# A decoder step of 1032 tokens on eight cores: smaller first transfers, residual adds on VectorE, spaced page gathers, 340 columns in the last token block

## The chip, the cores and the metric

The kernel runs on the 8 cores of one Trainium2 chip, cores 0 to 3 on one die and 4 to 7 on the other. Each core executes the same program on its own data. The metric is the device time in microseconds of the slowest core. The engines are called by their short names: PE is TensorE (its matmuls; PEld its weight loads), DVE is VectorE, ACT is ScalarE, POOL is GpSimd, SP is SyncE, which issues most transfers. psum names the accumulators in which matmuls end.

## The reference

One layer of a decoder is applied to a prompt of 1024 tokens and to 8 sample sequences of 4 tokens. Each core works on the prompt's 1024 rows and on one sample sequence of 4, together 1028 live tokens.

```python
def _rmsnorm(x, g):
    y = xf * lax.rsqrt(jnp.mean(xf * xf, axis=-1, keepdims=True) + NORM_EPS)
    return y * g

def _swiglu(x, wg, wu, wd):
    return (jax.nn.silu(x @ wg) * (x @ wu)) @ wd

def _layer(x, pemb, cos, sin, shift0, wkv0, attend, lw):
    f = _swiglu(_rmsnorm(h, lw["ffn1_pre_g"]), lw["ffn1_wg"], lw["ffn1_wu"], lw["ffn1_wd"])
    h = h + 0.5 * _rmsnorm(f, lw["ffn1_post_g"])
    u = _rmsnorm(h, lw["mix_pre_g"])
    c_q, c_kv, k_pe, rw, gates = jnp.split(u @ lw["w_in"], IN_SPLITS, axis=-1)
    ...
    o_lat = attend(q_lat, q_pe, c_kv, k_pe)          # causal for the prompt, paged for a sample
    ...
    h = h + _rmsnorm(mix @ lw["w_out"], lw["mix_post_g"])
    f = _swiglu(_rmsnorm(h, lw["ffn2_pre_g"]), lw["ffn2_wg"], lw["ffn2_wu"], lw["ffn2_wd"])
    h = h + 0.5 * _rmsnorm(f, lw["ffn2_post_g"])
    ...
```

D_MODEL is 1024, FFN_DIM 2816, IN_DIM some 4500; the sample attention reads 64 pages of 128 rows from a paged cache by a table of page numbers. All in float32.

## The kernel before, in words

**Tiling.** Tokens are padded to T = 1032 columns, in NTB = 3 blocks of TB = 344; LIVE = 1028 of them hold data, so the last block has 340 live columns. Model width is KC = 8 chunks of P = 128 rows. Every wide product is made exact to float32 by splitting both operands into a high and a low part; `mm3` (lines 99 to 101) then issues three matmuls (high by high, low by high, high by low) for one chunk and one block. ACT makes a high part by a copy to the rounded type, DVE the low part by subtracting it: lines 172 and 178 for the activations u (u_hi, u_lo), 721 and 725 for a weight tile (w_hi, w_lo).

**FFN 1** (`ffn_phase`, 11 steps and the prologue) comes first. A step has four up units (gate, up, gate, up; 72 matmuls each: 8 chunks by 3 blocks by 3) and two down units (24 output tiles of 6 matmuls), whose tiles DVE adds into x (line 906). Raw weights go through a ring of three slots of 512 KB, loaded by SP; unit (s, u) stands in slot u % 3, and its w_hi and w_lo in the slot of the same number. So unit (0, 3) and unit (1, 0) share slot 0, and the split of (1, 0) waits until the matmuls of (0, 3) are done.

**Its start** (`first_units`). Units 0 and 1 run chunk by chunk as x arrives: SP loads the first weight tile, x chunk 0, eight constants, the second weight tile, then x chunks 1 to 7. PE issues per chunk 9 matmuls of unit 0 and 9 of unit 1, and behind them the norm's sums of squares of that chunk (`pe_sum`, line 137: ones times squares, which ACT makes at line 132 in two buffers). From the sums ACT takes a root (line 143), DVE a reciprocal (148), PE spreads it over the partitions (156), ACT copies it out (n_rb, line 162), and DVE applies it to the gate of unit 0 (848), which frees that psum for unit 2.

**The handover** (`class Handover`) turns the end of FFN 1 into the input of the combined projection, tile by tile in 24 tiles (block, chunk): after the last down tiles, DVE scales x by the post-norm (line 289, `dve_scale`), POOL adds the old x (line 296, `pool_add`), ACT makes u_hi and the squares (302), DVE makes u_lo (309), and PE runs that chunk of the next projection. The old x comes back in 12 loads of 344 KB by SP (`sp_load`, line 224) into a ring of three pairs; load p waits until pair p - 3 has been added.

**Prompt attention** runs eight heads; per head DVE masks the scores (1470) and reduces them, ACT takes the exponential (1499, semaphore `exped`), PE turns the probabilities and multiplies, and DVE writes the last tokens (1482). Beside it POOL issues 16 indirect gathers of the sample's cache pages (`pool_pages`, lines 1378 and 1381; four groups of four, 0.59 MB each, 9.44 MB together), which the sample attention behind it uses. Nothing but the row numbers holds them back.

**Order.** All is written by hand, each engine's program a list with semaphore waits; no planner.

Of the kernel before, what the change touches and what calls it, by code (L numbers as in the profile page):

```python
# [14 lines left out]
P = 128  # L15
# [166 lines left out]
class Handover:  # L182
# [223 lines left out]
class InputTail:  # L406
# [163 lines left out]
    def pe_unit(self, pe, n, after_chunk):  # L570
        self.units.ready(pe, n)
        for b in range(NTB):
            pe.wait_ge(self.unit_out, 2 * b + n - 1 if n < 4 else n + 3)
            for c in range(KC):
                mm = self.units.mm(pe, self.ps[n % 2][:, b, 0:TB], n, c, self.hand.u_hi, self.hand.u_lo, token_block(b))
                after_chunk(b, c)
# [11 lines left out]
def ffn_phase(nc, env, name, constants, x, g_col, wgu, wd, buf, x_src, then):  # L588
# [4 lines left out]
    with Phase(nc) as ctx:  # L593
# [68 lines left out]

        def slot_free(eng, s, u):

            if s == NS and u == 4:
# [11 lines left out]
        constants_in = sem("constants_in")  # L677
        block = ctx.enter_context(nc.Block())

        def constants_here(eng):  # L680
            eng.wait_ge(constants_in, 16 * len(constants))
# [5 lines left out]
        def _(sp):  # L687
# [29 lines left out]
        def split_hi(act, s, u):  # L717
# [3 lines left out]
            act.activation(w_hi[:, slot, :], raw[:, slot, :], ACT.Copy).then_inc(hi_done, 1)  # L721

        def split_lo(dve, s, u):
            dve.wait_ge(hi_done, nth(s, u))
            dve.tensor_tensor(w_lo[:, u % 3, :], raw[:, u % 3, :], w_hi[:, u % 3, :],  # L725
                              ALU.subtract).then_inc(lo_done, 1)
# [13 lines left out]
        def _(act):  # L740
            split_hi(act, 0, 0)
            constants_here(act)
            for c in range(KC):
                x_in(act, c)
                act_hi(act, x, g_col, u_hi, c, u_hi_ready)
                if c == 0:
                    split_hi(act, 0, 1)
                norm.act_square(act, x, c)
            split_hi(act, 0, 2)
# [76 lines left out]
        def _(dve):  # L826
            split_lo(dve, 0, 0)
            constants_here(dve)
            for c in range(KC):
                x_in(dve, c)  # L830
                dve_lo(dve, x, g_col, u_hi, u_lo, c, u_hi_ready, u_lo_ready)
                if c == 0:
                    split_lo(dve, 0, 1)
            split_lo(dve, 0, 2)
# [64 lines left out]
            def add_tile(s, sv, n):  # L899
                dve.wait_ge(down_tile, (s - 1) * 24 + (n + 1))  # L900
                d, t = out_tile(s, n)
                a = x[:, d, t]
                if sv == 1:
                    dve.tensor_copy(a, ps_d[:, n % 2, 0:TB]).then_inc(added, 1)
                else:
                    dve.tensor_tensor(a, a, ps_d[:, n % 2, 0:TB], ALU.add).then_inc(added, 1)  # L906

            def handover(s, sv):
                hand.dve_gain(dve)
                for q in range(hand.POS):  # L910
# [6 lines left out]
                    if 15 <= q < 23:  # L917
                        hand.dve_scale(dve, q - 15)
                hand.dve_lo(dve, 0)
# [74 lines left out]
        def _(pool):  # L994
            for m in range(hand.POS):
                hand.pool_add(pool, m)
# [3 lines left out]
        def _(pe):  # L1000
            def first_units():

                for c in range(KC):
                    pe.wait_ge(u_lo_ready, c + 1)
                    if c == KC - 1:
                        norm.pe_sum(pe, ps_d[:, 1, :], c)
                    for u, ps in enumerate((ps_g, ps_u)):
                        if c == 0:
                            pe.wait_ge(lo_done, u + 1)
                        w = slice(c * P, (c + 1) * P)  # L1010
                        for b in range(NTB):
                            mm = mm3(pe, ps[:, b, 0:TB], w_hi[:, u, w], w_lo[:, u, w], u_hi[:, c, token_block(b)],
                                     u_lo[:, c, token_block(b)], c == 0, c == KC - 1)
                        if c == KC - 1:
                            mm.then_inc(up_done, 1)
                            norm.pe_spread(pe, nbanks, ((0, 1), (2,))[u])
# [2286 lines left out]
```

## Time and profile before

| | |
|---|---|
| time, median of 3 runs | 1727.53 us (1722.59 to 1736.95) |
| profiled execution | 1718.9 us, its span 1716.9 us (core 2, the slowest) |
| spans of the cores 0 to 7 | 1709.2, 1710.2, 1716.9, 1714.7, 1712.6, 1705.0, 1699.2, 1705.1 us |
| busy, core 2 | PE 1588.0 us (92%), DVE 670.7 (39%), ACT 390.0 (23%), POOL 103.9 (6%) |
| wide matmuls of `mm3` | 5616: six groups of 672 and three of 528 |
| FFN 1 | from the start to about 790 us |
| handover | about 780 to 825 us |
| prompt attention | about 1010 to 1066 us |

How to read it: times count from the first instruction of the core. PE's clock has two levels, 2.4 GHz and 1.2 GHz, and PEclk or "granted clock" is the share of the upper one that a stretch got: 1.00 is all upper, 0.5 would be all lower. "idle before <- X" names what ended the wait; "remote" is a release that the trace can't tie to an instruction of this core. Matmuls are pipelined, so the distance between two starts says what one costs, not its duration.

### The profile page before, as it was taken

The numbers are of one execution on the slowest core, as the hardware profiler recorded it, in microseconds if no ns is written. First come the engines' busy times: TensorE is split into PE (matmuls) and PEld (weight loads), VectorE is DVE, ScalarE is ACT, GpSimd is POOL, SyncE is SP. The second block draws the span as 40 slices with busy tenths as digits, with TensorE's granted clock in tenths as the row PEclk, the third lists the DMA queues.
The fourth block names the chain that finished last, engine by engine and source line by source line (L and its number), as shares of the span: only waits on it lengthen the run. The fifth ranks groups of instructions, "written<-read, shape, count | busy, mean of one in ns | idle before, by whom it ended". The sixth has DMA issues, their size and how long they took to land. (4 is left out here: it accounts for less than half of the span.)

```text
span 1716.9 us, 37507 instructions; the slowest of 8 cores (1699.2 to 1716.9 us)
## 1 busy us (share of the span) xinstructions
PE 1588.0 (92%) x17050; PEld 1464.4 (85%) x17050; DVE 670.7 (39%) x1166; ACT 390.0 (23%) x693; POOL 103.9 (6%) x110
## 2 busy tenths in 40 slices
PE   7999999999999999999999988957898999879996
PEld 5899999999999999987999746636777777679995
DVE  3334525434345245368522332544443445230003
ACT  5211111111111111126310133442323222120012
POOL 0000000000000000005200112221001101000000
PEclk9999999999999999999999997956667769899997
DMA  4211111102111111122223425340111100166980
GB/s 153 74 38 38 50 62 38 48 27 74 37 37 53 59 38 50 48 88 74 69 93 102 141 59 192 90 154 25 40 40 40 40 28 28 46 213 217 290 278 14
DMA packets 60142, 140.92 MB, mean 82 GB/s; under 512 B 14728, under 2 KB 29232, under 8 KB 59696
## 3 DMA queue, kind: packets, MB, share of 16 engines
q1 hardware_dynamic: 57680, 129.09, 23.7%
q0 software_dynamic: 2304, 9.44, 1.7%
q8 instruction: 135, 2.21, 0.6%
q14 instruction: 23, 0.19, 0.0%
HBM read 131.85 MB, written 6.64 MB: 81 GB/s over the span
## 5 line engine op out<-in xcount | busy, mean ns | idle before, releaser
L99 PE MATMUL f_psg<-f_u_hi,f_w_hi 128*128 128x344 f32 x672 | 220.2, 328 | 19.4 <-DVE f_u_lo L178 12.1
L99 PE MATMUL f_psu<-f_u_hi,f_w_hi 128*128 128x344 f32 x672 | 216.5, 322 | 0.0
L100 PE MATMUL f_psg<-f_u_lo,f_w_hi 128*128 128x344 f32 x672 | 216.2, 322 | 0.0
L101 PE MATMUL f_psg<-f_u_hi,f_w_lo 128*128 128x344 f32 x672 | 216.2, 322 | 0.0
L100 PE MATMUL f_psu<-f_u_lo,f_w_hi 128*128 128x344 f32 x672 | 216.0, 321 | 0.0
L101 PE MATMUL f_psu<-f_u_hi,f_w_lo 128*128 128x344 f32 x672 | 215.9, 321 | 0.0
L99 PE MATMUL f_psd<-f_hid_hi,f_w_hi 128*128 128x344 f32 x528 | 171.1, 324 | 2.2 <-DVE f_w_lo L737 1.5
L100 PE MATMUL f_psd<-f_hid_lo,f_w_hi 128*128 128x344 f32 x528 | 169.2, 321 | 0.0
L101 PE MATMUL f_psd<-f_hid_hi,f_w_lo 128*128 128x344 f32 x528 | 169.2, 320 | 0.0
L721 ACT ACTIVATE f_w_hi<-f_raw 128x1024 fp32r<-128x1024 f32 x65 | 67.6, 1054 | 395.8 <-PE f_psg L101 146.1
L99 PEld LDWEIGHTS f_psg<-f_u_hi,f_w_hi 128*128 128x128 f32 x672 | 127.4, 190 | 29.3 <-issue 14.8
L906 DVE TENSOR_TENSOR c_x<-c_x,f_psd 128x344 f32<-128x344 f32 x240 | 122.8, 512 | 63.8 <-PE f_psd L101 63.2
L725 DVE TENSOR_TENSOR f_w_lo<-f_raw,f_w_hi 128x1024 fp32r<-128x1024 f32 x55 | 66.5, 1224 | 178.7 <-ACT f_w_hi L721 178.7
L100 PEld LDWEIGHTS f_psg<-f_u_lo,f_w_hi 128*128 128x128 f32 x672 | 127.5, 190 | 0.5
L99 PEld LDWEIGHTS f_psu<-f_u_hi,f_w_hi 128*128 128x128 f32 x672 | 127.3, 189 | 0.5 <-issue 0.5
L101 PEld LDWEIGHTS f_psg<-f_u_hi,f_w_lo 128*128 128x128 f32 x672 | 127.6, 190 | 0.0
L101 PEld LDWEIGHTS f_psu<-f_u_hi,f_w_lo 128*128 128x128 f32 x672 | 127.5, 190 | 0.0
L100 PEld LDWEIGHTS f_psu<-f_u_lo,f_w_hi 128*128 128x128 f32 x672 | 127.4, 190 | 0.0
L99 PEld LDWEIGHTS f_psd<-f_hid_hi,f_w_hi 128*128 128x128 f32 x528 | 99.3, 188 | 6.7 <-DVE c_x L906 2.2
L100 PEld LDWEIGHTS f_psd<-f_hid_lo,f_w_hi 128*128 128x128 f32 x528 | 99.5, 189 | 0.2
L101 PEld LDWEIGHTS f_psd<-f_hid_hi,f_w_lo 128*128 128x128 f32 x528 | 99.3, 188 | 0.0
L2943 PE MATMUL tl_psw<-tl_u,ws_raw 128*128 128x132 f32 x704 | 84.4, 279 | 2.8 <-DVE tl_u L3050 2.8
(403 smaller groups left out, 2220.9 us busy)
## 6 DMA issues: line engine op xcount, KB each, us to landing
ws_raw<-in_tail_units SPq DMA_DIRECT2D x92, 512.0 KB, 5.2
f_raw<-in_ffn_gu SPq DMA_DIRECT2D x44, 512.0 KB, 5.3
f_raw<-in_ffn_d SPq DMA_DIRECT2D x22, 512.0 KB, 3.8
ws_raw<-in_w_in_units SPq DMA_DIRECT2D x16, 512.0 KB, 10.0
f_raw<-in_w_in_units SPq DMA_DIRECT2D x12, 512.0 KB, 4.1
proj<-c_x SPq DMA_DIRECT2D x9, 516.0 KB, 2.9
c_x<-in_x SPq DMA_DIRECT2D x8, 516.0 KB, 9.9
c_old<-in_x SPq DMA_DIRECT2D x12, 344.0 KB, 3.1
```

Source lines behind the costliest of these rows:

```text
L99: pe.matmul(out, w_hi, x_hi, start=start, stop=False)
L100: pe.matmul(out, w_hi, x_lo, start=False, stop=False)
L101: return pe.matmul(out, w_lo, x_hi, start=False, stop=stop)
L721: act.activation(w_hi[:, slot, :], raw[:, slot, :], ACT.Copy).then_inc(hi_done, 1)
L725: dve.tensor_tensor(w_lo[:, u % 3, :], raw[:, u % 3, :], w_hi[:, u % 3, :], ALU.subtract).then_inc(lo_done, 1)
L906: dve.tensor_tensor(a, a, ps_d[:, n % 2, 0:TB], ALU.add).then_inc(added, 1)
L2943: mm = pe.matmul(ps_w[:, 2 * (n % 2) + a, 0:W], stream.block(unit, c), u[:, c, :], start=c == 0, stop=c == KC - 1)
```

## The change

1. **The start.** x chunk 0 is loaded as block 0 and the rest; of units 0 and 1 the first 256 weight columns (chunks 0 and 1) are transfers of their own. Issues are divided between SP and ACT's queue. The constants but the gains and the ones come after x chunk 3. Each small piece is split into high and low by itself. Three float32 matmuls of 512 columns on a tile of ones stand ahead of everything on PE, and a one-column activation ahead on ACT. The sums of squares come after their chunk for chunks 0 to 3, those of 4 and 5 after chunk 4 and those of 6 and 7 after chunk 5; the three spreads stand after unit 1 instead of between the halves of units 0 and 1's last chunk. The weight split of unit (0, 2) moves up behind chunk 5.
2. **Slot 3.** The split parts of unit (0, 3) go to a fourth slot, so the split of (1, 0) no longer waits for (0, 3)'s matmuls but for those of (0, 0).
3. **The handover.** The 24 residual adds go from POOL to DVE, each behind the scale and the low part of its turn.
4. **The gathers.** Group g (1 to 3) waits for the exponential of head 2g - 1.
5. **340 columns.** All wide matmuls of the last token block, and DVE's adds of down tiles, take 340 columns; a memset zeroes the pad in two psum tiles.

```diff
+def live(t):
+    return slice(t.start, min(t.stop, LIVE))
...
-    def pool_add(self, pool, m):
+    def dve_add(self, dve, m):
         d, t = self.place(m)
-        pool.wait_ge(self.old_in[m // 2 % 3], 16 * (m // 6 + 1))
-        pool.wait_ge(self.scaled, m + 1)
-        pool.tensor_tensor(self.x[:, d, t], self.x[:, d, t], self.old[:, m // 2 % 3, m % 2, :], ALU.add)\
+        dve.wait_ge(self.old_in[m // 2 % 3], 16 * (m // 6 + 1))
+        dve.wait_ge(self.scaled, m + 1)
+        dve.tensor_tensor(self.x[:, d, t], self.x[:, d, t], self.old[:, m // 2 % 3, m % 2, :], ALU.add)\
             .then_inc(self.old_added, 1)
...
+        def w_slot(s, u):
+            return 3 if (s, u) == (0, 3) else slot_of(s, u)
+
         def slot_free(eng, s, u):
 
-            if s == NS and u == 4:
+            if (s, u) in ((0, 3), (1, 0)):
+                wait(eng, up_done, s)
+            elif s == NS and u == 4:
                 wait(eng, up_done, s * 4)
...
-            load(0, 0)
-            for c in range(KC):
+            def load_x(c):
                 sp.dma_start(x[:, c, :], x_src[:, c, :]).then_inc(x_loaded[c], 16)
-                if c == 0:
-                    for dst, src in constants:
-                        sp.dma_start(dst, src).then_inc(constants_in, 16)
-                    load(0, 1)
...
+            sp.dma_start(x[:, 0, token_block(0)], x_src[:, 0, token_block(0)]).then_inc(x0_in, 16)
+            sp.dma_start(raw[:, 1, w_first], wgu[1][:, w_first]).then_inc(w0_in[1], 16)
+            load_x(1)
+            load_rest(0)
+            load_rest(1)
+            sp.dma_start(*constants[1]).then_inc(ones_in, 16)
+            load_x(2)
+            load_x(3)
+            for dst, src in constants[2:]:
+                sp.dma_start(dst, src).then_inc(constants_in, 16)
+            for c in range(4, KC):
+                load_x(c)
...
+            act.dma_start(*constants[0]).then_inc(gains_in, 16)
+            act.dma_start(raw[:, 0, w_first], wgu[0][:, w_first]).then_inc(w0_in[0], 16)
+            act.dma_start(x[:, 0, TB:], x_src[:, 0, TB:]).then_inc(x_loaded[0], 16)
...
                 for m in range(8, 30):
                     if m < 24:
                         hand.dve_scale(dve, m)
                     hand.dve_lo(dve, m - 6)
+                    if m < 24:
+                        hand.dve_add(dve, m)
...
+                sums_after = {0: (0,), 1: (1,), 2: (2,), 3: (3,), 4: (4, 5), 5: (6, 7), 6: (), 7: ()}
...
+            pe.wait_ge(pads_zeroed, 2)
+            pe.wait_ge(warm_in, 1)
+            for _ in range(3):
+                pe.matmul(ps_d[:, 0, :], ones_wide[:, 0:P], ones_wide, start=True, stop=True)
...
-    def pool_pages(self, pool):
+    def pool_pages(self, pool, exped):
 
         for g in range(self.NG):
+            if g:
+                pool.wait_ge(exped, 2 * g)
             pool.tensor_tensor(self.holder[:, g:g + 1], self.env.ones[0:1, 0:1], self.env.ones[0:1, 0:1], ALU.mult)
```

ACT's program at the start, before: f_w_hi are weight parts, f_u_hi activation parts, n_sq squares.

```order
L721 ACTIVATE f_w_hi<-f_raw 128x1024 [waits f1_loaded0]
L172 ACTIVATE f_u_hi<-c_x,c_gains 128x1032 [waits f1_x_loaded0,f1_constants_in]
L721 ACTIVATE f_w_hi<-f_raw 128x1024 [waits f1_loaded1]
L132 ACTIVATE n_sq<-c_x 128x1032
L172 ACTIVATE f_u_hi<-c_x,c_gains 128x1032 [waits f1_x_loaded1]
L132 ACTIVATE n_sq<-c_x 128x1032
```

The same place now:

```order
L773 ACTIVATE f_u_hi<-c_x,c_gains 128x344 [waits f1_x0_in,f1_gains_in]
L777 ACTIVATE f_w_hi<-f_raw 128x256 [waits f1_w0_in0]
L773 ACTIVATE f_u_hi<-c_x,c_gains 128x344 [waits f1_x_loaded0]
L773 ACTIVATE f_u_hi<-c_x,c_gains 128x344
L777 ACTIVATE f_w_hi<-f_raw 128x256 [waits f1_w0_in1]
L180 ACTIVATE f_u_hi<-c_x,c_gains 128x1032 [waits f1_x_loaded1]
L777 ACTIVATE f_w_hi<-f_raw 128x768 [waits f1_loaded0]
L777 ACTIVATE f_w_hi<-f_raw 128x768 [waits f1_loaded1]
L132 ACTIVATE n_sq<-c_x 128x1032 x2
```

The squares of chunk 0, which stood behind the second weight split, stand behind the remainders of both weight tiles and chunk 1's high part.

DVE's program in the handover, before: c_x is x, f_psd the psum of the down tiles.

```order
L906 TENSOR_TENSOR c_x<-c_x,f_psd 128x344
L309 SCALAR_TENSOR_TENSOR f_u_lo<-c_x,c_gains,f_u_hi 128x344 x2
L289 SCALAR_TENSOR_TENSOR c_x<-c_x,f1h_gain,n_rb 128x344
L309 SCALAR_TENSOR_TENSOR f_u_lo<-c_x,c_gains,f_u_hi 128x344
L289 SCALAR_TENSOR_TENSOR c_x<-c_x,f1h_gain,n_rb 128x344
```

The same place now (lines 289 and 309 have become 297 and 317; 304 is the residual add):

```order
L986 TENSOR_TENSOR c_x<-c_x,f_psd 128x340
L304 TENSOR_TENSOR c_x<-c_x,c_old 128x344
L317 SCALAR_TENSOR_TENSOR f_u_lo<-c_x,c_gains,f_u_hi 128x344 x2
L297 SCALAR_TENSOR_TENSOR c_x<-c_x,f1h_gain,n_rb 128x344
L317 SCALAR_TENSOR_TENSOR f_u_lo<-c_x,c_gains,f_u_hi 128x344
L304 TENSOR_TENSOR c_x<-c_x,c_old 128x344
L297 SCALAR_TENSOR_TENSOR c_x<-c_x,f1h_gain,n_rb 128x344
```

One operation more per tile stands in DVE's queue, the one that POOL had.

## Rows read from the trace of the kernel before

**Rows 1.** The page: span, and two of the nine groups of wide matmuls.

```profile
span 1716.9 us, 37507 instructions; the slowest of 8 cores (1699.2 to 1716.9 us)
...
L99 PE MATMUL f_psg<-f_u_hi,f_w_hi 128*128 128x344 f32 x672 | 220.2, 328 | 19.4 <-DVE f_u_lo L178 12.1
...
L99 PE MATMUL f_psd<-f_hid_hi,f_w_hi 128*128 128x344 f32 x528 | 171.1, 324 | 2.2 <-DVE f_w_lo L737 1.5
```

**Rows 2.** Spans and clocks of single cores.

```profile
core 2: 1716.9 us, clock 0.914
...
core 4: 1712.6 us, clock 0.908
```

**Rows 3.** Stretches of core 2: busy (count) by engine, PEclk, DMA share, GB/s.

```profile
12.11:17.12 5.01, 5.01 (x17) 5.01 (x18) 2.71 (x3) 3.76 (x4) 0.00 (x0) 1.00 0.98 309
17.12:43.05 25.93, 25.93 (x167) 19.67 (x166) 9.58 (x8) 14.43 (x14) 0.00 (x0) 1.00 0.26 93
...
200.00:700.00 500.00, 500.00 (x3171) 499.05 (x3170) 215.70 (x335) 74.09 (x72) 0.00 (x0) 1.00 0.14 48
```

**Rows 4.** ACT's timeline at the start: start, duration, operation, idle before.

```profile
4.38 1.06 ACT L721 ACTIVATE f_w_hi<-f_raw 128x1024 fp32r<-128x1024 f32 x1 [2.35 <-DMA f_raw<-in_ffn_gu]
9.41 1.15 ACT L172 ACTIVATE f_u_hi<-c_x,c_gains 128x1032 fp32r<-128x1032 f32 x1 [3.98 <-DMA c_g_kv<-in_g_kv]
...
45.31 0.81 ACT L162 ACTIVATE n_rb<-f_psd 128x344 f32<-128x344 f32 x2 [3.26 <-PE f_psd L156]
```

**Rows 5.** PE's timeline, 40 to 80 us, same columns.

```profile
40.09 1.36 PE L137 MATMUL f_psd<-n_sq,c_ones 128*32 128x344 f32 x12
...
44.43 0.85 PE L156 MATMUL f_psd<-n_rs,c_ones 1*128 1x344 f32 x4 [1.38 <-DVE n_rs L148]
...
49.08 0.42 PE L99 MATMUL f_psg<-f_u_hi,f_w_hi 128*128 128x344 f32 x1
...
74.47 0.42 PE L99 MATMUL f_psg<-f_u_hi,f_w_hi 128*128 128x344 f32 x1 [2.47 <-DVE f_w_lo L725]
...
76.08 0.49 PE L99 MATMUL f_psg<-f_u_hi,f_w_hi 128*128 128x344 f32 x1
...
79.23 0.36 PE L101 MATMUL f_psg<-f_u_hi,f_w_lo 128*128 128x344 f32 x1
```

**Rows 6.** Core 4: PE's timeline, start of unit 2.

```profile
46.31 0.43 PE L99 MATMUL f_psg<-f_u_hi,f_w_hi 128*128 128x344 f32 x1
```

**Rows 7.** DVE's timeline in the handover, same columns.

```profile
792.37 0.51 DVE L906 TENSOR_TENSOR c_x<-c_x,f_psd 128x344 f32<-128x344 f32 x1 [0.22 <-PE f_psd L101]
792.80 1.27 DVE L309 SCALAR_TENSOR_TENSOR f_u_lo<-c_x,c_gains,f_u_hi 128x344 fp32r<-128x344 f32 x2
794.00 0.57 DVE L289 SCALAR_TENSOR_TENSOR c_x<-c_x,f1h_gain,n_rb 128x344 f32<-128x344 f32 x1
794.49 0.57 DVE L309 SCALAR_TENSOR_TENSOR f_u_lo<-c_x,c_gains,f_u_hi 128x344 fp32r<-128x344 f32 x1
794.97 1.24 DVE L289 SCALAR_TENSOR_TENSOR c_x<-c_x,f1h_gain,n_rb 128x344 f32<-128x344 f32 x1
796.14 0.56 DVE L309 SCALAR_TENSOR_TENSOR f_u_lo<-c_x,c_gains,f_u_hi 128x344 fp32r<-128x344 f32 x1
...
822.89 3.18 DVE L309 SCALAR_TENSOR_TENSOR f_u_lo<-c_x,c_gains,f_u_hi 128x344 fp32r<-128x344 f32 x5
```

**Rows 8.** The handover: POOL's timeline, PE's waits, loads of the old x.

```profile
794.71 1.13 POOL L296 TENSOR_TENSOR c_x<-c_x,c_old 128x344 f32<-128x344 f32 x1 [1.49 <-DVE c_x L289]
...
PE f_psg L99 <- DVE f_u_lo L309: 4.6, 5, 1.5
...
DMA to landing us min/median/max: 2.9/3.1/6.5
```

**Rows 9.** Waits of DVE (core 2) and the gathers in 1015 to 1070 us.

```profile
DVE pa_masked_s L1470 <- remote: 12.9, 1, 12.9
...
sp_pages<-in_cache,sp_rows_at POOLq DMA_INDIRECT x16, 12.9
```

More of the change, by code:

```diff
@@ L167, in token_block, with live_width @@
     return slice(b * TB, (b + 1) * TB)
+def live(t):
+    return slice(t.start, min(t.stop, LIVE))
+def live_width(t):
+    return live(t).stop - t.start
 def act_hi(act, x, g, hi, c, hi_ready):
@@ L740, in _, with x0_hi_block, first_hi @@
         def _(act):
-            split_hi(act, 0, 0)
-            constants_here(act)
-            for c in range(KC):
+            def x0_hi_block(b):
+                act.activation(u_hi[:, 0, token_block(b)], x[:, 0, token_block(b)], ACT.Copy, scale=g_col[:, 0:1])\
+                    .then_inc(x0_hi if b < NTB - 1 else u_hi_ready, 1)
+            def first_hi(u, cols, done):
+                act.activation(w_hi[:, u, cols], raw[:, u, cols], ACT.Copy).then_inc(done, 1)
+            act.dma_start(*constants[0]).then_inc(gains_in, 16)
+            act.dma_start(raw[:, 0, w_first], wgu[0][:, w_first]).then_inc(w0_in[0], 16)
+            act.dma_start(x[:, 0, TB:], x_src[:, 0, TB:]).then_inc(x_loaded[0], 16)
+            act.wait_ge(warm_in, 1)
+            act.activation(buf.sd[:, 0:1], ones_wide[:, 0:1], ACT.Copy)
+            act.wait_ge(gains_in, 16)
+            act.wait_ge(x0_in, 16)
+            x0_hi_block(0)
+            act.wait_ge(w0_in[0], 16)
+            first_hi(0, w_first, w0_hi)
+            x_in(act, 0)
+            x0_hi_block(1)
+            x0_hi_block(2)
+            act.wait_ge(w0_in[1], 16)
+            first_hi(1, w_first, w0_hi)
+            x_in(act, 1)
+            act_hi(act, x, g_col, u_hi, 1, u_hi_ready)
+            for u in range(2):
+                act.wait_ge(loaded[u], 16)
+                first_hi(u, w_rest, hi_done)
+            norm.act_square(act, x, 0)
+            norm.act_square(act, x, 1)
+            for c in range(2, KC):
                 x_in(act, c)
                 act_hi(act, x, g_col, u_hi, c, u_hi_ready)
-                if c == 0:
-                    split_hi(act, 0, 1)
                 norm.act_square(act, x, c)
-            split_hi(act, 0, 2)
+                if c == 5:
+                    split_hi(act, 0, 2)
+            constants_here(act)
             norm.act_root(act, ps_d[:, 1, :])
@@ L826, in _, with x0_lo_block, first_lo @@
         def _(dve):
-            split_lo(dve, 0, 0)
-            constants_here(dve)
[L829 to L834, printed above, removed]
+            def x0_lo_block(b):
+                if b < NTB - 1:
+                    dve.wait_ge(x0_hi, b + 1)
+                else:
+                    dve.wait_ge(u_hi_ready, 1)
+                t = token_block(b)
+                dve.scalar_tensor_tensor(out=u_lo[:, 0, t], in0=x[:, 0, t], scalar=g_col[:, 0:1], in1=u_hi[:, 0, t],
+                                         op0=ALU.mult, op1=ALU.subtract).then_inc(x0_lo if b < NTB - 1 else u_lo_ready, 1)
+            def first_lo(u, cols, split, done):
+                dve.wait_ge(split, u + 1)
+                dve.tensor_tensor(w_lo[:, u, cols], raw[:, u, cols], w_hi[:, u, cols], ALU.subtract).then_inc(done, 1)
+            for ps in (ps_g, ps_u):
+                dve.memset(ps[:, NTB - 1, LIVE - (NTB - 1) * TB:TB], 0.0).then_inc(pads_zeroed, 1)
+            dve.memset(ones_wide, 1.0).then_inc(warm_in, 1)
+            dve.wait_ge(gains_in, 16)
+            x0_lo_block(0)
+            first_lo(0, w_first, w0_hi, w0_lo)
+            x0_lo_block(1)
+            x0_lo_block(2)
+            first_lo(1, w_first, w0_hi, w0_lo)
+            dve_lo(dve, x, g_col, u_hi, u_lo, 1, u_hi_ready, u_lo_ready)
+            first_lo(0, w_rest, hi_done, lo_done)
+            first_lo(1, w_rest, hi_done, lo_done)
+            for c in range(2, KC):
+                dve_lo(dve, x, g_col, u_hi, u_lo, c, u_hi_ready, u_lo_ready)
+                if c == 5:
+                    split_lo(dve, 0, 2)
+            constants_here(dve)
             norm.dve_reciprocal(dve)
@@ L1011, in first_units @@
                         for b in range(NTB):
-                            mm = mm3(pe, ps[:, b, 0:TB], w_hi[:, u, w], w_lo[:, u, w], u_hi[:, c, token_block(b)],
-                                     u_lo[:, c, token_block(b)], c == 0, c == KC - 1)
+                            if (c, u) == (0, 0) and b < NTB - 1:
+                                pe.wait_ge(x0_lo, b + 1)
+                            elif (c, u) == (0, 0):
+                                pe.wait_ge(u_lo_ready, 1)
+                            t = live(token_block(b))
+                            mm = mm3(pe, ps[:, b, 0:live_width(t)], w_hi[:, u, w], w_lo[:, u, w], u_hi[:, c, t],
+                                     u_lo[:, c, t], c == 0, c == KC - 1)
                         if c == KC - 1:
                             mm.then_inc(up_done, 1)
-                            norm.pe_spread(pe, nbanks, ((0, 1), (2,))[u])
-                    if c < KC - 1:
-                        norm.pe_sum(pe, ps_d[:, 1, :], c)
+                    if c == 0:
+                        pe.wait_ge(ones_in, 16)
+                    for done in sums_after[c]:
+                        norm.pe_sum(pe, ps_d[:, 1, :], done)
+                norm.pe_spread(pe, nbanks)
             def up_unit(s, u):
@@ L1489, in _ @@
             sample.pool_prepare(pool)
-            sample.pool_pages(pool)
+            sample.pool_pages(pool, exped)
         @block.scalar
```

58 lines of the change are left out of this document (34 added, 24 removed).

## The prediction

> **What bounds the kernel now.** I read the page first: PE is busy 1588.0 of 1716.9 us, and the nine groups of wide matmuls, six of 672 and three of 528, hold most of it [rows 1]. So what shortens the kernel either takes a gap out of PE's stream or makes its matmuls cheaper. Next the cores: the slowest is core 2 with 1716.9 us, but core 4 on the other die has 1712.6 [rows 2]; a gain has to reach both. Then the stretches: from 200 to 700 us PE never pauses, 500 us for 3171 records [rows 3], which is 0.158 us each; there DVE, ACT and the transfers are hidden completely, and only columns can help. The gaps lie at the ends of FFN 1: 12.1 us before the first matmul [rows 1], waits around 43 and 72 us [rows 5], the handover [rows 7, 8], and prompt attention [rows 9].
>
> **The start.** Before, ACT gets the first weights at 4.38 us and then waits 3.98 us for the last constant before chunk 0's high part at 9.41 [rows 4]; PE starts at 12.11. Its first 18 matmuls take 5.01 us [rows 3], 0.28 each, twice the later distance, so 1.2 GHz, though the profile grants 1.00 in that stretch. At the upper level 18 cost 18 x 0.157 = 2.83. From 17.12 to 43.05 come 117 wide matmuls (13 half chunks of 9) and 8 sums: 25.93 - 117 x 0.157 = 7.5, so 0.94 a sum and 3.77 a chunk. Two sums in a row take 1.36 [rows 5].
>
> After: the pieces that the second weight tile's remainder ends come to 2.1 MB. At 309 GB/s [rows 3] that is 6.8 us; 0.5 MB had landed by 4.38 [rows 4], so the transfers run from about 2.5 and this lands at about 9.3. Chunk 0 needs only 0.8 MB, so PE runs it (2.83) from about 6.5 to 9.4, at the upper level if the three leading matmuls raise the clock. Then it waits for the squares of chunk 0, which ACT now makes behind the remainder's split: 9.3 + 0.8 (three quarters of 1.06) + 1.05 = 11.1, a pause of some 1.7 us. With the sum chunk 1 starts at 12.0. Then 3 x 3.77, 2 x (2.83 + 1.36), 2 x 2.83: 37.4. All spreads follow unit 1, and PE can't begin unit 2 before n_rb and the gate are out: ACT's copy starts 0.9 us after the spread's start [rows 4, 5], DVE's gate behind it, 2.1 us together. Root and reciprocal, which cost PE 1.38 [rows 5], start 5 us earlier than PE's end and lie under chunks 6 and 7, table load included. Unit 2 starts at 39.5, where it started at 49.08 [rows 5] on core 2 and at 46.31 on core 4 [rows 6]: **9.6 us** and 6.8. Core 2's extra is a stretch at 1.2 GHz behind the 1.38 us gap, which core 4 didn't fall into. The two new pauses could start such a stretch, at 12 x (0.286 - 0.157) = 1.6 us each; I take none and keep 3.2 for the range.
>
> **Slot 3.** At 72 us PE waits 2.47 us for the weight's low part [rows 5]; it stood behind the matmuls of (0, 3), 11 us of PE work. Now only (0, 0) holds it, which ended some 30 us before, and the two splits (1.06 and 1.2) fit into idle ACT and DVE. The gap goes: **2.5 us**. On core 2, the matmuls from 76.08 to 79.23 are 0.286 apart [rows 5], another 1.6 that goes with the gap: 4.1 there, 2.5 elsewhere. If the split were late anyway, the 2.5 would stay; nothing in the queue says so.
>
> **340 columns.** A third of 5616 wide matmuls [rows 1], 1872, lose 4 columns. 344 columns at 2.4 GHz are 143 ns of the 157 measured, and at 1.2 GHz 287 of 286 [rows 5], so distance follows the columns: 1872 x 4 / 2.4 = **3.1 us**. Below it lies 0, if the weight loads set the pace: PEld is busy 499.05 of the same 500 us [rows 3]. I take 3.1, because the doubling of the distance at the lower level is that of the columns.
>
> The Trainium skill ("TensorE: Matmul & The Clock Gate", section "Back-to-back issue gap") says that in a stream of weight loads and matmuls both set the distance, and gives 81 ns at 128 columns and 131 at 512. That slope would make the edit worth an estimated 1.0 us. Here 344 columns already take 157 ns, above both, so the trace does not bear the figures out.
>
> **The handover.** DVE sits between scale and low part without a pause. A scale takes 0.57 when POOL is idle (794.00) and 1.24 (794.97) while POOL's 1.13 us add runs [rows 7, 8]: one tile is 794.49 to 796.14, 1.65 us. After the change it is scale 0.49, low part 0.49 (starts 794.00, 794.49, 794.97) and add 0.43 (792.37 to 792.80): 1.41. That is a gain of 0.24 on some 12 tiles, and a loss of 0.43 on the 4 that met no add; the diagonals, three of them also slowed, and the weight splits between stay. From the first low part at 792.80 to the eighteenth, some 30.6 us before (822.89 begins it [rows 7]), I get 27.8, with 0.4 from the scale loop ahead. PE waits for this 4.6 us in five pieces [rows 8], so DVE is what it follows: **3.2 us**. The bounds are 0 (an add that costs what POOL's interference did) and 6.2 (all 4.6 and the 1.6 of a low-clock stretch behind them). POOL's 24 adds hid nothing else. DVE now blocks when an old-x load is late: load p may start 5 tiles ahead, 5 x 1.41 - 0.43 = 6.6 us, and loads land in 3.1 (at most 6.5) [rows 8].
>
> **The gathers.** In prompt attention DVE stands 12.9 us on a remote release while 16 gathers are in flight, each 12.9 from issue to landing [rows 9]. The trace has such a wait on the four cores of die 0 and on none of die 1. The first two groups still go back to back, since head 1's exponential is done by the time the first is issued; the third moves little and the fourth by a few us, so the stall shortens, perhaps by half. For the end it counts nothing: core 4 has no such stall, and after the other edits it ends as late as core 2 (the sum below). I take **0**, with -12 and +5 as bounds where a die's state differs. The fourth group is used 30 us into the sample attention, so its later issue is covered; POOL has nothing else queued behind these waits but the end of the phase.
>
> **The sum.** Core 2: 9.6 + 4.1 + 3.1 + 3.2 = 20.0, span 1696.9. Core 4: 6.8 + 2.5 + 3.1 + 3.2 = 15.6, span 1697.0. The slowest gains 19.9; the profiled execution took 1718.9, so 1699. The median shown, 1727.53, is 0.5% above that execution; the same share gives **1708 us**.
>
> **Rivals.**
> 1. *The small gains fail.* Columns give nothing (-3.1) and the new pauses drop the clock (-3.2): gain 13.6, time 1714. For it: PEld's 499.05 of 500; the drop behind 1.38 us on core 2. Against: core 4 kept its clock. Within 1%.
> 2. *The stall wanders to die 1.* Core 4 then gets 12: gain 8, time 1719. For it: die 1 runs the same gathers. Against: fewer are in flight.
> 3. *Every spaced group brings its own stall.* If each of three waits stops DVE for 12.9 us as the one did [rows 9], 38.7 stand where 12.9 stood: 25.8 lost against 20.0 gained, 6 us slower, 1734; at 17 us each it is 19 slower, beyond 1%. It decides from a total of 33 us of such waits on the slowest core. For it: one burst of gathers did stop DVE for that long. Against: a later group finds an emptier queue.
> 4. *Old-x loads late on DVE.* At 10 us landing, 3.4 us per 5 tiles, 12 us in all: gain 8, 1719. The longest was 6.5 [rows 8].
> 5. *The stall goes and the disturbed executions with it.* If the 8.6 us between the median and the profiled execution are such stalls, the median gains up to 28: 1699.
>
> **How the numbers follow.** Forecast 0.51; rival 1 0.22; 2 0.08; 3 0.06; 4 0.04; 5 0.09. One per cent, about what a measurement of this kernel can tell from no change, is 17.3 us. The forecast's own range, 1703 to 1712, ends just beyond that limit, so 0.03 of it goes to "same". With rival 5, faster gets 0.57; rivals 1, 2 and 4, half of rival 3 and that piece give "same" 0.40; the other half of rival 3 is slower, 0.03. The range runs from a little below rival 5 to rivals 2 and 4, 1696 to 1720, and leaves out rival 3 and the far ends of the bounds.
>
> **What would show it.** Right: PE's first wide matmul near 6.5, unit 2 near 39.5, no wait at 72; distance 0.155 in the last block; scales of 0.57 throughout, and PE's wait for the low part under 2 us in the handover. Wrong: a pause at 9 us beyond 2, matmuls 0.28 apart behind it, old-x loads as DVE's releaser, remote waits in prompt attention on die 1, or a slowest core that was not slowed by any of these.

## The result, and the profile after

| | before | changed |
|---|---|---|
| time, median | 1729.0 us of 4 runs | 1702.36 us of 4 runs |
| profiled execution | 1718.9 us | 1700.09 us |
| span of the slowest core | 1716.9 us (core 2) | 1698.3 us (core 4) |

The ratio of the times is 0.9857, with a 95% interval of 0.9819 to 0.9895: 1.4% faster, some 25 us, where 20 were forecast. (One of the four runs, at 1787 us, had a die at a low clock and is left out of the ratio.) In a second comparison the same kernel had 0.985 [0.982, 0.9881].

The page's first line and the spans of single cores after, against [rows 1, 2].

```profile
span 1698.3 us, 37529 instructions; the slowest of 8 cores (1679.8 to 1698.3 us)
```

```profile
core 2: 1695.1 us, clock 0.916
core 3: 1687.0 us, clock 0.919
core 4: 1698.3 us, clock 0.913
```

Both cores of the sum end close to the forecast, 1695.1 and 1698.3 against 1696.9 and 1697.0. The stages say that this is not because its terms held. Each row is the difference of two marks read from PE's and DVE's starts, in us; unit (s, u) is up unit u of step s of FFN 1:

| stage | core 2 before | after | core 4 before | after | forecast gain (2 / 4) |
|---|---|---|---|---|---|
| to the start of unit (0, 2) | 49.08 | 44.60 | 46.31 | 45.07 | 9.6 / 6.8 |
| units (0, 2) and (0, 3), gap with it | 25.39 | 24.22 | 25.39 | 22.67 | 4.1 / 2.5 (part in the next row) |
| from there to the first scale of the handover | 706.38 | 701.60 | 704.79 | 701.65 | most of the 3.1 of columns |
| scale loop | 12.80 | 12.39 | 12.79 | 12.39 | 0.4 of 3.2 |
| from there to the next projection's third unit | 37.13 | 33.89 | 37.15 | 33.92 | 2.8 of 3.2 |
| ten more units | 116.78 | 116.34 | 116.78 | 116.34 | 0.4 of 3.1 |
| to the first masked scores | 69.24 | 71.66 | 68.73 | 70.12 | 0 |
| prompt attention, to the last tokens | 50.36 | 38.75 | 45.10 | 40.35 | 0 |
| the rest | 649.73 | 651.61 | 655.56 | 655.80 | 0 |
| all | 1716.89 | 1695.06 | 1712.61 | 1698.30 | 20.0 / 15.6 |

The start fell short by 5.1 and 5.6 us; prompt attention, priced at nothing, gave 11.6 and 4.8. The stretch to the first masked scores and the rest have no forecast gain, and came out 0.2 to 2.4 us longer; between the eight cores of one execution the way to the first masked scores differs by 5 us, so these differences are given to no edit.

**The start.** PE's timeline of core 4 after (start, duration, operation, idle before):

```profile
1.65 4.82 PE L1200 MATMUL f_psd<-n_rb 128*128 128x512 f32 x6 [1.65 <-DVE n_rb L900]
6.83 0.43 PE L99 MATMUL f_psg<-f_u_hi,f_w_hi 128*128 128x344 f32 x1 [0.36 <-DVE f_w_lo L896]
7.09 0.32 PE L100 MATMUL f_psg<-f_u_lo,f_w_hi 128*128 128x344 f32 x1
...
12.46 0.66 PE L99 MATMUL f_psg<-f_u_hi,f_w_hi 128*128 128x344 f32 x1 [4.89 <-DVE f_u_lo L891]
12.91 0.49 PE L100 MATMUL f_psg<-f_u_lo,f_w_hi 128*128 128x344 f32 x1
13.20 0.49 PE L101 MATMUL f_psg<-f_u_hi,f_w_lo 128*128 128x344 f32 x1
...
45.07 0.43 PE L99 MATMUL f_psg<-f_u_hi,f_w_hi 128*128 128x344 f32 x1
```

The first wide matmul comes at 6.83, as forecast (6.5). But after the three of block 0 PE stands 4.89 us, and then runs at 1.2 GHz again (starts 0.29 apart). ACT's timeline of the same core says for what:

```profile
5.90 0.42 ACT L777 ACTIVATE f_w_hi<-f_raw 128x256 fp32r<-128x256 f32 x1 [0.28 <-DMA f_raw<-in_ffn_gu]
11.21 1.05 ACT L773 ACTIVATE f_u_hi<-c_x,c_gains 128x344 fp32r<-128x344 f32 x2 [4.90 <-DMA c_x<-in_x]
```

The larger part of x chunk 0, on ACT's queue, landed at 11.2. From chunk 1 on the forecast holds: it starts at 17.26 instead of 12.0, and from there to unit (0, 2) PE takes 27.8 us, where 27.5 were forecast. The stretches of core 2 after (busy and count of PE, PEld, DVE, ACT, POOL, then granted clock, DMA share, GB/s):

```profile
3.00:6.00 3.00, 3.00 (x5) 0.87 (x3) 0.58 (x1) 1.46 (x4) 0.00 (x0) 1.00 1.02 183
6.00:9.00 3.00, 0.86 (x4) 0.46 (x3) 0.43 (x1) 0.16 (x1) 0.00 (x0) 1.00 0.86 200
9.00:12.00 3.00, 0.00 (x0) 0.00 (x0) 0.46 (x1) 1.07 (x3) 0.00 (x0) 0.97 1.00 329
12.00:15.00 3.00, 2.83 (x10) 2.83 (x11) 2.57 (x5) 3.00 (x5) 0.00 (x0) 0.50 0.92 306
```

The DMA engines are busy to 0.86 and more, but carry 183 and 200 GB/s from 3 to 9 us, not the 309 of [rows 3]; and the granted clock is down to 0.50 behind the pause.

**The handover.** DVE's timeline of core 4 after, to be read against [rows 7]:

```profile
782.61 0.57 DVE L317 SCALAR_TENSOR_TENSOR f_u_lo<-c_x,c_gains,f_u_hi 128x344 fp32r<-128x344 f32 x1
783.10 0.51 DVE L304 TENSOR_TENSOR c_x<-c_x,c_old 128x344 f32<-128x344 f32 x1
783.53 0.57 DVE L297 SCALAR_TENSOR_TENSOR c_x<-c_x,f1h_gain,n_rb 128x344 f32<-128x344 f32 x1
784.02 0.57 DVE L317 SCALAR_TENSOR_TENSOR f_u_lo<-c_x,c_gains,f_u_hi 128x344 fp32r<-128x344 f32 x1
```

A tile is 782.61 to 784.02, 1.41 us, to the hundredth the forecast. No add waits for a load of the old x. PE's wait for low parts in the handover (total, times, longest), 4.6 in [rows 8], stays larger than the forecast's under 2:

```profile
PE f_psg L99 <- DVE f_u_lo L317: 3.6, 6, 1.5
```

**Prompt attention.** DVE's waits in 1000 to 1045 us, first the longest group on core 2, then the remote one on core 4 (total, times, longest):

```profile
DVE pa_masked_s L1569 <- PE pa_s L1525: 9.1, 5, 2.1
```

```profile
DVE pa_masked_s L1569 <- remote: 4.9, 1, 4.9
```

The remote wait of 12.9 us of [rows 9] is gone from core 2, and core 4 alone has one left, of 4.9 us. On core 2 the new waits did little to get there: counted from the first gather, the third group goes out 1.2 us later than before and the fourth 5.1. Core 4's gain in this stage is not theirs: before, it had no remote wait there but a low clock. Its attention stage before, then after (busy and count by engine, granted clock, DMA share, GB/s):

```profile
1011.95:1057.05 45.10, 41.13 (x218) 31.92 (x216) 22.50 (x30) 17.94 (x32) 16.06 (x20) 0.77 0.66 211
```

```profile
1002.15:1042.50 40.35, 34.21 (x217) 26.87 (x216) 22.49 (x30) 18.14 (x32) 16.07 (x20) 0.96 0.76 236
```

Core 6 of the kernel before, without a remote wait and with its clock at 0.96, took 38.9.

### The profile page after: what moved, and what is told of

Same layout as the page of the kernel before. It is cut to its first block and busy times, and to the rows that moved or that the text cites. A ratio compares the mean times of both kernels' runs of the same rounds, so it can differ in the third digit from the quotient of the medians.

```text
span 1698.3 us, 37529 instructions; the slowest of 8 cores (1679.8 to 1698.3 us)
## 1 busy us (share of the span) xinstructions
PE 1581.6 (93%) x17056; PEld 1458.6 (86%) x17056; DVE 667.0 (39%) x1197; ACT 390.1 (23%) x698; POOL 76.4 (4%) x86
## 5 line engine op out<-in xcount | busy, mean ns | idle before, releaser
L99 PE MATMUL f_psg<-f_u_hi,f_w_hi 128*128 128x344 f32 (+1 forms) x672 | 219.1, 326 | 8.9 <-DVE f_u_lo L891 4.9
L99 PE MATMUL f_psu<-f_u_hi,f_w_hi 128*128 128x344 f32 (+1 forms) x672 | 215.2, 320 | 0.0
L100 PE MATMUL f_psu<-f_u_lo,f_w_hi 128*128 128x344 f32 (+1 forms) x672 | 214.8, 320 | 0.0
L100 PE MATMUL f_psg<-f_u_lo,f_w_hi 128*128 128x344 f32 (+1 forms) x672 | 214.8, 320 | 0.0
L101 PE MATMUL f_psg<-f_u_hi,f_w_lo 128*128 128x344 f32 (+1 forms) x672 | 214.7, 319 | 0.0
L101 PE MATMUL f_psu<-f_u_hi,f_w_lo 128*128 128x344 f32 (+1 forms) x672 | 214.5, 319 | 0.0
L99 PE MATMUL f_psd<-f_hid_hi,f_w_hi 128*128 128x344 f32 (+1 forms) x528 | 171.1, 324 | 2.2 <-DVE f_w_lo L768 1.5
L100 PE MATMUL f_psd<-f_hid_lo,f_w_hi 128*128 128x344 f32 (+1 forms) x528 | 168.7, 320 | 0.0
L101 PE MATMUL f_psd<-f_hid_hi,f_w_lo 128*128 128x344 f32 (+1 forms) x528 | 168.6, 319 | 0.0
L986 DVE TENSOR_TENSOR c_x<-c_x,f_psd 128x344 f32<-128x344 f32 (+1 forms) x240 | 122.4, 510 | 62.8 <-PE f_psd L101 62.5
```

Of the source, the lines that this page charges most:

```text
L99: pe.matmul(out, w_hi, x_hi, start=start, stop=False)
L100: pe.matmul(out, w_hi, x_lo, start=False, stop=False)
L101: return pe.matmul(out, w_lo, x_hi, start=False, stop=stop)
L986: dve.tensor_tensor(a, a, ps_d[:, n % 2, 0:live_width(t)], ALU.add).then_inc(added, 1)
```

## The experiments

Each comes with the changed kernel as its base unless it says otherwise. "Attention stage" is the stage of the table above.

**1. The gathers' waits taken out.**

```diff
-            if g:
-                pool.wait_ge(exped, 2 * g)
```

> The changed kernel without the three waits of the page gathers. Theory A (many gathers in flight stop an engine in prompt attention, and the spacing is what took the 12.9 us wait of DVE away): the stage from the first masked scores to the last tokens, 38.8 to 40.4 us on all cores with the spacing, is back at 45 to 55 us on several cores, with a remote wait of DVE or ACT of 4 to 13 us there; the slowest core is 5 to 12 us later, 1706 to 1714 us. Theory B (the 12.9 us belonged to that one execution, whatever the gathers do): the stage stays at 39 to 45 us on all cores, no remote wait over 5 us, and the time is within 4 us of 1702.

Ratio to the kernel before 0.9942 [0.9899, 0.9986], where the changed kernel has 0.9857. The attention stage was 49.9, 53.7, 47.8 and 56.0 us on cores 0 to 3, 38.8 to 39.8 on cores 4 to 7. DVE's waits on core 3 in 1000 to 1060 us:

```profile
DVE pa_masked_s L1567 <- remote: 12.9, 1, 12.9
```

Theory A holds, on die 0 as before the change; the slowest core is some 0.85% later (0.9942 against 0.9857), about 14 us, more than expected. The two ratios come from two comparisons, and their intervals leave some 10 us either way.

**2. The waits alone, on the kernel before.** The same lines added to it, and nothing else.

> The kernel before with nothing but the three waits of the page gathers added. Theory A (the spacing takes the stall away by itself): the stage from the first masked scores to the last tokens is 39 to 41 us on all cores, where it was 38.9 to 55.7; the slowest core becomes one that had no long stall, and the time falls by 4 to 12 us, to 1717 to 1725. Theory B (the stall isn't the gathers'): stage lengths as before, up to 50 us, and the time within 4 us of 1729. Start, gap at 72 us and handover as before, to 0.3 us.

0.9919 [0.989, 0.9947], 1713.95 us median: about 14 us by the ratio, 12 by the medians. Attention stage 38.9 to 39.8 us on seven cores, 43.6 on core 3. With and without the other edits the waits are worth 12 to 14 us, about half of the whole gain.

**3. The start: x chunk 0 on SP's queue.** The larger part second in SP's queue, and in a second kernel also the squares of chunks 0 and 1 ahead of the splits of the weight remainders.

```diff
+            sp.dma_start(x[:, 0, TB:], x_src[:, 0, TB:]).then_inc(x_loaded[0], 16)
             sp.dma_start(raw[:, 1, w_first], wgu[1][:, w_first]).then_inc(w0_in[1], 16)
...
-            act.dma_start(x[:, 0, TB:], x_src[:, 0, TB:]).then_inc(x_loaded[0], 16)
...
+            norm.act_square(act, x, 0)
+            norm.act_square(act, x, 1)
             for u in range(2):
                 act.wait_ge(loaded[u], 16)
                 first_hi(u, w_rest, hi_done)
-            norm.act_square(act, x, 0)
-            norm.act_square(act, x, 1)
```

> As the one before, but the squares stay behind the splits of the remainders. By theory A of the start PE runs chunk 0 without the 4.9 us wait, then waits 3 to 5 us for the first squares, which stand behind remainders that land near 12.6 us: chunk 1 starts near 15.5 and unit 2 at 43 to 44.5. If the squares' place did not matter, unit 2 would start where it does with the squares moved, within 0.5 us. By theory B it starts at 44.5 or later.

> The changed kernel with the larger part of x chunk 0 moved from ACT's queue to the second place in SP's, and on ACT the squares of chunks 0 and 1 ahead of the splits of the weight remainders. Theory A (that piece is late because its queue gets only the smaller share of the 16 DMA engines beside SP's, which already moves what is needed later): it lands at 6 to 8 us instead of 11.2, PE's wait of 4.9 us inside chunk 0 goes, and unit 2 starts at 39.5 to 41.5 us on all cores, where it starts at 44.6 to 45.7; the time falls by 4 to 6 us, to about 1697. Theory B (the small packets hold the engines at 140 to 215 GB/s up to 9 us whatever the queue): the wait moves to chunk 1 or 2, for x or for the weight remainders, and unit 2 starts at 43.5 us or later; time within 2 us of 1702.

Without the squares moved, unit (0, 2) starts at 43.8 to 46.1 us; with them at 41.7 to 44.1. So the squares' place is worth some 1.5 us; where they stay behind, PE waits 0.5 to 5.3 us for them on six cores. But neither theory holds as put: the wait inside chunk 0 goes, and another stands ahead of the chunk. PE on core 2, squares moved:

```profile
9.31 0.42 PE L99 MATMUL f_psg<-f_u_hi,f_w_hi 128*128 128x344 f32 x1 [2.47 <-DVE f_w_lo L896]
```

Now the first weight columns are late, beside what was moved up; on cores 0, 1, 3, 5 and 7 PE then also waits 0.8 to 2.9 us for the ones that the sums need, which stand behind the weight remainders. The times (1700.9 us for the one run without the squares moved, ratio 0.9842 [0.975, 0.9934] with them) don't separate these from the changed kernel. In this execution cores 2 and 3 had an attention stage of 50.2 us in spite of the spacing.

**4. The start with whole rows.** w0, x0, w1, x1 as single transfers in this order on SP, the gains alone on ACT's queue; the first two weight tiles are split whole, and the squares of chunks 0 and 1 stand right behind their chunk's turn.

```diff
-            sp.dma_start(x[:, 0, token_block(0)], x_src[:, 0, token_block(0)]).then_inc(x0_in, 16)
-            sp.dma_start(raw[:, 1, w_first], wgu[1][:, w_first]).then_inc(w0_in[1], 16)
-            load_x(1)
-            load_rest(0)
-            load_rest(1)
+            load(0, 0)
+            load_x(0)
+            load(0, 1)
+            load_x(1)
```

> The start with whole rows alone, the gathers as in the changed kernel. Theory A: start as in the run with both edits to 0.5 us, unit 2 at 39.5 to 41.5 us on all cores; theory B: 43.5 us or later. The attention stage as in the changed kernel, 39 to 41 us on most cores, up to 50 on some.

Unit (0, 2) at 43.1 to 45.4 us, 44.2 on the mean: theory B's place, but for two cores at 43.1 and 43.3. The one run took 1696.7 us. ACT's timeline and the stretches of core 2:

```profile
4.29 1.06 ACT L772 ACTIVATE f_w_hi<-f_raw 128x1024 fp32r<-128x1024 f32 x1 [1.62 <-DMA f_raw<-in_ffn_gu]
8.55 1.53 ACT L768 ACTIVATE f_u_hi<-c_x,c_gains 128x344 fp32r<-128x344 f32 x3 [3.20 <-DMA c_x<-in_x]
```

```profile
3.00:6.00 3.00, 3.00 (x4) 1.01 (x3) 0.62 (x1) 1.06 (x1) 0.00 (x0) 1.00 1.02 259
6.00:9.00 3.00, 1.10 (x2) 0.00 (x0) 0.61 (x1) 0.45 (x1) 0.00 (x0) 1.00 0.96 256
```

The rate is up, from 183 and 200 to 259 and 256 GB/s, and over the eight cores from 152 to 228 to 238 to 271; the edit has both longer rows (4 KB) and one queue instead of two, so which of them did it is not separated. Yet x0, of which with w0 1 MB is needed, lands only at 8.5 us, when some 1.7 MB have moved (142 GB/s in 1 to 3 us, then these rates): part of what is issued behind it has moved before it lands.

**5. What is behind held back.** As 3 with the squares moved, and SP waits for chunk 0 before it issues x1 and the rest.

```diff
+            x_in(sp, 0)
             load_x(1)
             load_rest(0)
```

> The start with the larger part of x chunk 0 second in SP's queue and the squares moved ahead, and now SP issues x chunk 1, the weight remainders and all behind them only when chunk 0 has landed. Theory C (transfers in flight share the engines instead of being served in order, so what is issued behind delays what is needed first): chunk 0 lands at 5 to 6.5 us, PE runs it without a wait over 1 us, chunk 1 starts at 11 to 12.5 and unit 2 at 38.5 to 41 us on all cores, where it is 41.7 to 44.1 without the hold and 44.6 to 45.7 in the changed kernel. Theory B (the packets' size sets the pace): chunk 0 lands at 7.5 us or later as without the hold, what is held back lands later by the hold, and unit 2 starts at 43.5 or later. The time would fall with theory C by 3 to 6 us against the changed kernel, to about 1695.

Chunk 0 runs earlier now (SP's next issue is at 6.40 on core 5, PE's first wide matmul at 6.2 to 8.0 on all cores, where it was 7.6 to 9.7 without the hold). The larger part of x chunk 0 stands in the same place of the same queue in both kernels, and takes 3.9 to 5.7 us from issue to landing instead of 5.2 to 7.1: what is issued behind a transfer does delay it. But unit (0, 2) starts at 41.0 to 48.0 us, 44.1 on the mean. The stretches of core 5 show why, and PE what it waits for then:

```profile
6.00:9.00 3.00, 2.61 (x10) 1.30 (x9) 1.83 (x4) 1.67 (x4) 0.00 (x0) 1.00 0.38 83
```

```profile
15.87 1.37 PE L137 MATMUL f_psd<-n_sq,c_ones 128*32 128x344 f32 x6 [5.11 <-DMA c_ones<-in_ones]
```

Theory C is right for the first chunk and theory B for the end: on core 5 the engines run at 83 GB/s while the next transfers start up, and all that is held back, the ones with it, lands later. The ratio, 0.9831 [0.9759, 0.9903], is not apart from the changed kernel's.

**6. The columns back at 344.**

```diff
-    return slice(t.start, min(t.stop, LIVE))
+    return slice(t.start, t.stop)
```

> The changed kernel with 344 columns in the last token block everywhere. If columns set the distance of matmuls, 4 / 2.4 = 1.67 ns each: from unit (1, 0) to the first scale of the handover 1488 such matmuls, 2.5 us more than 701.61; the ten units behind the handover 240, 0.4 us more than 116.34. If weight loads set it, both stay within 0.2 us. If the whole difference to the kernel before is the columns' (2.1 ns each), 704.8 and 116.8.

704.7 us from unit (1, 0) to the first scale, against 701.6, and 116.78 for the ten units against 116.34, alike on all eight cores. That is 3.1 / 1488 = 2.1 ns and 0.44 / 240 = 1.8 ns a matmul: columns do set the distance, and each costs a little more than 1 / 2.4 ns. Nearly all of the difference to the kernel before in this stage on core 4 (704.79) is theirs. The whole times of the single runs of this experiment and the next two, 1700.0, 1700.2 and 1702.0 us, lie among those of the changed kernel and show none of it; the stages do.

**7. The adds back on POOL.** Lines as before the change, `pool_add` on the gpsimd engine.

> The changed kernel with the 24 residual adds back on POOL. Theory: POOL's add slows DVE's scale from 0.57 to 1.23 us, and this sets the handover: the stretch from the first to the last matmul unit of the handover, 33.9 us, is back at 36.8 to 37.2, and the scale loop ahead of it 12.8 instead of 12.39. Rival (340 columns or the earlier stages gave it): 33.9 to 34.5.

37.1 us again for the handover against 33.9, and 12.8 for the scale loop against 12.39: 3.6 us together, on all cores. DVE's timeline, then POOL's, core 0:

```profile
783.40 0.56 DVE L297 SCALAR_TENSOR_TENSOR c_x<-c_x,f1h_gain,n_rb 128x344 f32<-128x344 f32 x1
783.89 0.56 DVE L317 SCALAR_TENSOR_TENSOR f_u_lo<-c_x,c_gains,f_u_hi 128x344 fp32r<-128x344 f32 x1
784.38 1.25 DVE L297 SCALAR_TENSOR_TENSOR c_x<-c_x,f1h_gain,n_rb 128x344 f32<-128x344 f32 x1
```

```profile
784.11 1.14 POOL L304 TENSOR_TENSOR c_x<-c_x,c_old 128x344 f32<-128x344 f32 x1 [1.49 <-DVE c_x L297]
```

The scale with a POOL add beside it takes 1.25, the one without 0.56. The Trainium skill ("SBUF — State Buffer", section "SBUF: two separate sides") says that a VectorE operation with two SBUF inputs and a GpSimd operation that reads SBUF use one port pair in common, which the one that starts first holds for its whole instruction while the other blocks; the trace agrees: the add starts at 784.11, the scale at 784.38, and the scale takes 1.25 against 0.56.

**8. The old slot.** Unit (0, 3) split into slot 0 again.

```diff
-            return 3 if (s, u) == (0, 3) else slot_of(s, u)
+            return slot_of(s, u)
...
-            if (s, u) in ((0, 3), (1, 0)):
-                wait(eng, up_done, s)
-            elif s == NS and u == 4:
+            if s == NS and u == 4:
```

> The changed kernel with the split of unit (0, 3) in slot 0 again. Theory: PE waits for the low part of (1, 0) again, 2.4 us; units (0, 2) and (0, 3) together take 25.1 to 25.4 us instead of 22.67 on cores whose clock stays up, and 1.6 more where it falls behind the wait. Rival (the earlier split of unit (0, 2) already removes the wait): 22.7.

The two units take 25.34 us on six cores and 26.88 on two, against 22.67 and 24.21: the wait is worth 2.7 us. On cores 0, 1, 3 and 5 a stretch of matmuls 0.29 apart follows it, and the stage behind is 1.6 us longer too (703.2 against 701.6). PE on core 4, where the view names no releaser; the pause stands where that for DVE's low part stood in [rows 5]:

```profile
71.19 0.39 PE L99 MATMUL f_psg<-f_u_hi,f_w_hi 128*128 128x344 f32 x1 [2.51 <-issue]
```

**9. The gathers in pairs.** Pair k waits for the exponential of head k - 1, alone, and together with the start of experiment 4.

```diff
-            if g:
-                pool.wait_ge(exped, 2 * g)
...
             for t in range(self.NS):
+                if t % 2 == 0:
+                    if 2 * g + t // 2:
+                        pool.wait_ge(exped, 2 * g + t // 2)
```

> The changed kernel with the 16 page gathers issued in pairs, pair k (1 to 7) after head k - 1's exponential, so that at most four or so are in flight instead of eight. Theory A (the more gathers in flight, the longer an engine of prompt attention stands): no remote wait over 2 us on any core, the attention stage 38.7 to 40.5 us on all cores, and the median 2 to 6 us under the changed kernel's of the same job, since in some executions the burst of eight still stops one (50.2 us on cores 2 and 3 of the run with the moved squares). Theory B (eight in flight are few enough, what is left is chance): stages and time as the changed kernel's, within 2 us. If the last pair came too late, the sample attention behind would be longer by more than 2 us on all cores.

> The gathers in pairs as above, and a start with whole rows: both first weight tiles and x chunks 0 and 1 as single transfers on SP's queue in the order w0, x0, w1, x1, the gains alone on ACT's queue; chunk 0 is still split into high and low by blocks, and the squares of chunks 0 and 1 stand right behind their chunk's turn. Theory A of the start (packets of 4 KB move at about 300 GB/s, those of 1 to 2.7 KB at 140 to 215): w0 lands near 4.4 us, x0 near 6, w1 near 7.7, x1 near 9.4; PE starts chunk 0 at 7 to 8.5 us, has chunk 1 at 11.5 to 13, and unit 2 starts at 39.5 to 41.5 us, 4 to 6 us ahead of the changed kernel's. Theory B (the transfers need their time whatever their shape): unit 2 at 43.5 or later. With both edits the median should be 6 to 11 us under the changed kernel's of the same job.

> The changed kernel, for comparison within this job: 1700 to 1706 us, 20 to 25 us under the kernel before of the same job; unit 2 at 44.5 to 45.8 us; the attention stage near 39 to 41 us on most cores, and over 43 us on one to three cores in some executions.

In the two profiles with pairs no core has an attention stage over 45.1 us. The time shows nothing of it: 0.9905 [0.9847, 0.9964] for the pairs, 0.985 [0.982, 0.9881] for the changed kernel beside them; the four times of the kernel with both edits, 1696 to 1748 us, allow no comparison. Whether pairs beat groups of four is open. The start of the kernel with both edits came out as in experiment 4, unit (0, 2) at 42.8 to 45.3 us.

**All profiles together.** Attention stages over 47 us, by core: without spacing 8 of 16 (the kernel before and experiment 1). With groups of four, 5 of 80 in ten profiles (48.2, 50.2, 50.2, 50.3, 49.5). With pairs 0 of 16. All of these are on die 0, but the stall is not die 0's alone: in experiment 4 cores 6 and 7 have stages of 46.7 and 46.4 us, and DVE there waits on remote releases:

```profile
DVE pa_masked_s L1552 <- remote: 9.4, 2, 7.7
```

```profile
DVE pa_masked_s L1552 <- remote: 6.5, 1, 6.5
```

**The spans of single cores, all runs.** In each of the 24 runs of the kernel before that entered the ratios of the experiments, one die ends later than the other, by 8 to 20 us between the medians of their cores: die 0 in the 19 runs beside experiments 1 to 3 and 5 to 8, die 1 in the 5 beside experiments 4 and 9. For experiments 1 and 2 and the kernel before beside them, medians over the runs of the die's median core, in us:

| | die 0 | die 1 |
|---|---|---|
| the kernel before | 1717.8 | 1704.1 |
| all edits but the waits (experiment 1) | 1706.4 | 1691.0 |
| the waits alone (experiment 2) | 1706.7 | 1704.6 |

The waits take 11 us from the die that is late and nothing from the other; the other edits take 11 to 13 from both.

## Why the prediction was right, and where not

**The sum** said 20 us and 1708, the runs some 25 and 1702.4, inside the range of 1696 to 1720. That it came so near is in part luck: a term that was some 5 us too large stood beside one of 11 to 14 us that was left out.

**The start failed.** The step was "Chunk 0 needs only 0.8 MB, so PE runs it (2.83) from about 6.5 to 9.4": it took the transfers as served in the order of need at 309 GB/s. Measured: 183 and 200 GB/s up to 9 us, and the 344 KB that chunk 0 lacked landed at 11.2 us, together with what is needed later. The gain was 4.5 us on core 2 and 1.2 on core 4 instead of 9.6 and 6.8. Behind chunk 0 the forecast of the start held (27.8 us against 27.5). Experiments 3 to 5 changed queue, shape and order and each moved the wait elsewhere; none started unit (0, 2) below 41 us on more than one core. The Trainium skill ("DMA: Bandwidth & Descriptors", section "Queues, rings and completion order") says that each of the 16 engines takes turns between the queues it has work for, packet by packet; the late piece on ACT's queue agrees with that (11.2 us), though experiment 5 shows that a transfer is delayed within one queue too (3.9 to 5.7 us to landing with little behind it, 5.2 to 7.1 with more). The forecast pause for the squares is not there: no core of the changed kernel waits for them, as the chunk ran so late that ACT had made them; experiment 3 shows the pause once the one ahead of it is gone.

**The gathers failed.** "I take 0" rested on one execution, in which core 4 had no stall and would end as late as core 2. It was late beside a low clock (0.77 in prompt attention, and 0.908 over the span, the lowest of the eight cores). That execution, 1718.9 us, was a quick one: the median was 1729, and the two dies were 7.5 us apart (1712.5 and 1705.0), where the 24 runs above have 8 to 20. So in most of them the die with the stall sets the time alone, and taking it away counts nearly whole. Experiments 1 and 2 put the term at 12 to 14 us, the spans of the dies at 11. That the later die is the one that stands in prompt attention is seen in the profiles; for the runs without one it is inferred. The mechanism was half seen: the first eight gathers do go back to back, but the stall did not halve, it went on most cores. Rival 5, that the disturbed executions go with the stall (1699 us, chance 0.09), came nearer to the measured 1702.4 than the forecast.

**Slot 3 held**: 2.7 us (forecast 2.5). The stretch at 1.2 GHz behind the old gap is gone from core 2 too, 1.6 us in the next row of the table; but a new one of the same length follows the start of unit (0, 2) there, behind the pause at the new spreads (24.22 against 22.67 on core 4). The prediction had kept that for the range.

**Columns held, a little small**: 3.1 us in the one stage and 0.44 in the other, near 3.9 over 1872 matmuls at 2.1 ns, against 3.1. The slope of the Trainium skill ("TensorE: Matmul & The Clock Gate", section "Back-to-back issue gap"), by which it was an estimated 1.0 us, does not agree with experiment 6, and the measurement decides.

**The handover held**: 3.6 us (forecast 3.2), the tile at 1.41 as worked out. No old-x load was late for DVE (rival 4), and the spaced groups did not each bring a stall (rival 3): core 4's 4.9 us is the only remote wait left.

**Open.** What holds DVE and ACT in prompt attention isn't shown. The wait ends on something that the trace does not tie to an instruction of the core, while the DMA engines are busy to 0.96 and more; but so they are on core 6 of the kernel before (0.98 to 1.00), which does not stand. Neither why it falls on one die and not on the other, nor whether pairs end it, could be settled. What the start would give if its transfers landed in the order of need was not reached by any experiment.

## What to carry to other kernels

A stall that one execution shows on some cores is not free because a spared core ended as late there: look why that core was late (here its clock), compare that execution's time with the median, and read the spans of single cores in the other runs. Small first transfers help only as far as what is issued behind them stays out of their way: add up all bytes in flight, at the rate measured for such transfers, before counting a start as earlier. An operation moved from POOL to a full DVE can still gain, when POOL's version slowed its neighbours by more than the operation itself costs.

## What the runs showed of the hardware

From 3 to 9 us the start with first rows of 1 to 2.7 KB on two queues moved 152 to 228 GB/s, and the one with rows of 4 KB on one queue 238 to 271 (183 and 200 against 259 and 256 on core 2, with the DMA engines busy to 0.86 or more in both). Behind the pause in chunk 0, 4.8 us on core 2, the granted clock fell to 0.50 although three float32 matmuls had run up to 6.5 us. Sixteen page gathers of 0.59 MB issued back to back stopped DVE for 11 to 14 us on four of eight cores, all of one die; with the third group 1.2 us and the fourth 5.1 us later the wait was gone from core 2, and spacing them was worth about as much as all other edits together.
